# Second attention of a three-block layer stack: the score product with the compressed keys issued first instead of last

## The chip, the cores and the metric

The kernel runs on one core of a Trainium2 chip. The metric is the device time of one execution in microseconds (us). Lower is better.

## The reference, cut to what matters

The reference applies three blocks to a sequence of 512 tokens of width 1024. The change touches the attention inside the second block. It has 16 heads of width 64 in 4 key groups, and each query attends three key sets: 31 compressed keys (each made from 32 tokens), the selected keys (8 of 8 blocks are selected at this length, so all keys up to the query), and a window of 512 keys. Each set has a softmax of its own, and the three results are added with gates.

```python
def block_fn(args):
    ci, qb, gb = args
    ...
    s = jnp.einsum('bgnqd,bgkd->bgnqk', qb, k_cmp).astype(jnp.float32) * scale \
        - slopes[:, :, None, None] * d_c.astype(jnp.float32)
    p_cmp = masked_softmax(s, d_c >= 0)
    o_cmp = jnp.einsum('bgnqk,bgkd->bgnqd', p_cmp.astype(v_cmp.dtype), v_cmp)
    ...
    s = jnp.einsum('bgnqd,bgqkld->bgnqkl', qb, kg).astype(jnp.float32) * scale \
        - slopes[:, :, None, None, None] * d_s.astype(jnp.float32)
    ...
    s = jnp.einsum('bgnqd,bgkd->bgnqk', qb, kwb).astype(jnp.float32) * scale \
        - slopes[:, :, None, None] * d_w.astype(jnp.float32)
    ...
    g = jax.nn.sigmoid(gb)
    return g[..., 0:1] * o_cmp + g[..., 1:2] * o_slc + g[..., 2:3] * o_win
```

## The kernel before, in words

All arrays stand transposed, with features on the 128 partitions and the 512 tokens along the free axis. Weights stream through a ring of eight 512 KB slots. GpSimd splits each weight tile into a high and a low part (L288, L290), and TensorE multiplies by three products (`three`, L298, L299, L300), so a tile takes 24 matmuls of 128x512 (`tile_columns`).

The second attention stands in `hybrid_block`, as one stage between two projection stages. It runs over 64 steps (`NU`): eight head pairs `p`, in each pair two heads (`off` 0 or 64, the partitions that hold the head), in each head four query tiles `i` of 128 queries. `unit(n)` gives these. In a step with query tile `i` the causal width is `w = 128 * (i + 1)`: 128, 256, 384 or 512 keys. The order of TensorE's work is written out by hand. Step `n` has:

1. the transposes of the probabilities of step `n` (L1356 for the compressed keys, L1359 for the others), after a wait on VectorE (`p_done`) and on ScalarE (`pt_done`);
2. `qk(n + 2)`, the three score products of the step after next, after a wait on `qk_free` (VectorE has read the scores before);
3. one weight tile of a projection that has nothing to do with the attention (`tile_columns` on bank 7, 24 matmuls), which covers the softmax of other steps;
4. in the last step of a pair, the products with the values (L1374, L1377, L1383).

The three products of `qk` have 64 contraction rows each. `rows` are the 64 partitions that hold the head's queries in `qt`, and `others` the other 64, where a copy `qs` of the queries lies. The selected-key product (L1331, bank 0) and the compressed-key product (L1334, bank 2) contract over `rows`, and the window product (L1332, bank 1) over `others`. The operands are plain 32-bit floats. The last of the three raises `qk_done`. VectorE waits for it in `front(n)` (L1484), adds the position bias to the three score tiles (L1484, L1486, L1488), takes maxima (L1492, L1494); ScalarE takes exponentials (L1397); `back(n)` on VectorE scales them (L1501, L1505) and raises `p_done`. The queue of VectorE holds `front(n + 2)` and then `back(n + 1)` in step `n`.

```python
nc.tensor.matmul(psum[:, 0, 0:w], q, ks[rows, p // 4, 0:w], start=True, stop=True)
nc.tensor.matmul(psum[:, 1, 0:w], qs[p % 2][others, i * P:(i + 1) * P], kw[others, p // 4, 0:w],
                 start=True, stop=True)
nc.tensor.matmul(psum[:, 2, 0:N_CMP], q, kcmp[rows, g * N_CMP:(g + 1) * N_CMP], start=True,
                 stop=True).then_inc(qk_done, 1)
```

The first attention (in `first_block`) has a similar `qk`: one product of 512 keys on `rows` (L851), then two of 128 keys on `others` (L854). It isn't touched, and the prediction reads it for comparison.

Of the kernel before, what the change touches and what calls it, by code (L numbers as in the profile page):

```python
# [33 lines left out]
N_CMP = 31  # L34
# [86 lines left out]
def build(nc, d, out_t):  # L121
# [3 lines left out]
    with ctx:  # L125
# [42 lines left out]
        psum = ctx.enter_context(nc.psum_tensor("psum", [P, 8, S], F32))  # L168
# [12 lines left out]
        def tiles(t0, n):  # L181

            return arena[:, t0 * S:(t0 + n) * S].rearrange("p (k n) -> p k n", n=S)
# [30 lines left out]
        def bank_take(pe, b):  # L214

            if bk_uses[b]:
                pe.wait_ge(bk_free[b], bk_uses[b])
            bk_uses[b] += 1
# [83 lines left out]
        def tile_columns(pe, t, bank, hi, lo, k0=0, n_k=KT, lo_sem=None, kept=None):  # L302

            pe.wait_ge(w_split, split_no[t] + 1)
            w_hi, w_lo = parts_of(t)
            if k0 == 0:
                bank_take(pe, bank)
            for k in range(KT):
                if lo_sem is not None:
                    pe.wait_ge(lo_sem, k0 + k + 1)  # L310
                if kept is not None and k == KT - 1:
                    pe.wait_ge(*kept)
                last = three(psum[:, bank], w_hi[:, k], w_lo[:, k], hi[k0 + k], lo[k0 + k],
                             k0 + k == 0, k0 + k == n_k - 1)
            last.then_inc(w_used, 1 if kept is None else 2)
# [152 lines left out]
        def mod_group(pe, t0, vec, bank):  # L468

            bank_take(pe, bank)  # L470
            for q in range(4):
                t = t0 + q
                pe.wait_ge(w_in[t % RING], 16 * (t // RING + 1))
                for kk in range(2):
                    k = 2 * q + kk
                    last = strip_product(vec, k, bank, wide(t % RING)[:, kk])
                last.then_inc(w_used, 1)
# [16 lines left out]
        def mod_turn_in(pe, n, row, area, row_in, turned):  # L494

            pe.wait_ge(row_in, n + 1)
            for m in range(4):
                last = nc.tensor.matmul(area[:, 2 * m:2 * m + 2], row[:, m * P:(m + 1) * P], ccol("strips", 0, 2),
                                        start=True, stop=True, skip_group_check=True)
            last.then_inc(turned, 1)  # L500
# [539 lines left out]
        def hybrid_block(block, squared, summed_k):  # L1040
# [44 lines left out]
            ks, kw = tiles(48, 2), tiles(50, 2)  # L1085
# [4 lines left out]
            kcmp = arena[:, 58 * S:58 * S + 124]  # L1090
# [20 lines left out]
            @block.sync  # L1111
            def _(sp):
                sp.dma_start(tiles(46, 1)[:, 0, 0:KT * 48], d["w_gl"]).then_inc(gl_w_in, 16)
                for i in range(2):
                    sp.dma_start(stack[i][:, 4], d["pos"][:, i * HS:(i + 1) * HS]).then_inc(pos_in, 16)
                load_tiles(sp, T0 + RING, P0 - T0)
# [190 lines left out]
            def kind_of(n):  # L1307
                return slots[n][0] if 0 <= n < NU and slots[n] else None

            def unit(n):  # L1310
                p, u = n // UN, n % UN
                g = 2 * (p // 4) + u // 4
                return p, HD * (u // 4), u % 4, g, 4 * g + p % 4

            @block.tensor
            def _(pe):
                def qk(n):
                    p, off, i, g, head = unit(n)
                    w, rows, others = P * (i + 1), slice(off, off + HD), slice(HD - off, P - off)
                    if n % UN == 0:  # L1320
                        pe.wait_ge(qs_in, 32 * (p + 1))
                    if n % UN == 0 and p:
                        pe.wait_ge(q_in, p)
                    if n == 0:
                        pe.wait_ge(cmp_in, 1)
                        for b in range(3):
                            bank_take(pe, b)
                    if n >= 1:
                        pe.wait_ge(qk_free, n)
                    q = qt[rows, p % 2, i * P:(i + 1) * P]  # L1330
                    nc.tensor.matmul(psum[:, 0, 0:w], q, ks[rows, p // 4, 0:w], start=True, stop=True)  # L1331
                    nc.tensor.matmul(psum[:, 1, 0:w], qs[p % 2][others, i * P:(i + 1) * P], kw[others, p // 4, 0:w],  # L1332
                                     start=True, stop=True)
                    nc.tensor.matmul(psum[:, 2, 0:N_CMP], q, kcmp[rows, g * N_CMP:(g + 1) * N_CMP], start=True,  # L1334
                                     stop=True).then_inc(qk_done, 1)
                qk(0)
                pe.wait_ge(v_in, 1)
                qk(1)
                pe.wait_ge(gl_in, 1)
                for j in range(4):  # L1340
                    last = nc.tensor.transpose(psum[:, 3, 48 * j:48 * (j + 1)], gate_rows[:, j * P:(j + 1) * P],
                                               ident[0:48, 0:48])
                last.then_inc(gl_turned, 1)
                tile_columns(pe, at["z", 0], 7, h_hi, h_lo)
                for b in range(3, 7):
                    bank_take(pe, b)
                for n in range(NU):
                    p, off, i, g, head = unit(n)
                    job = slots[n]
                    w = P * (i + 1)  # L1350
                    pe.wait_ge(p_done, n + 1)
                    if n >= 1:
                        pe.wait_ge(pt_done, n)
                    if kind_of(n - 1) == "mod":
                        mod_turn_in(pe, mod_no[slots[n - 1]], row, mod_area, row_in, turned)
                    nc.tensor.transpose(psum[0:N_CMP, 3, 0:P], score[n % 3][:, 0:N_CMP], ident)  # L1356
                    for c in range(2 * (i + 1)):
                        to = c if c <= i else 3 * i + 2 - c
                        last = nc.tensor.transpose(psum[:, 4 + to // 4, (to % 4) * P:(to % 4 + 1) * P],  # L1359
                                                   score[n % 3][:, 32 + c * P:32 + (c + 1) * P], ident)  # L1360
                    last.then_inc(tr_done, 1)
                    if n + 2 < NU:
                        qk(n + 2)
                    if kind_of(n) == "mod":
                        mod_group(pe, at[job], c3, 7)
                    else:
                        tile_columns(pe, at[job], 7, h_hi, h_lo)
                    pe.wait_ge(pt_done, n + 1)
                    if n % UN < 7:
                        continue  # L1370
                    if p:
                        pe.wait_ge(gate_done, p)
                    g_a, g_b = g - 1, g
                    nc.tensor.matmul(psum[0:HD, 6], vcmp[:, HD * g_a:HD * g_b], prob_c, start=True, stop=False,  # L1374
                                     skip_group_check=True)
                    for part in range(2):
                        nc.tensor.matmul(psum[HD:P, 6, 256 * part:256 * (part + 1)], vcmp[:, HD * g_b:HD * (g_b + 1)],  # L1377
                                         prob_b[part], start=(part == 0), stop=False, skip_group_check=True)
                    for c in range(4):
                        for kind, first in ((0, 4 * c), (1, 16 - 3 * c)):  # L1380
                            for half, to in ((0, g_a), (1, g_b)):
                                v_c = 256 * kind + HD * to
                                last = nc.tensor.matmul(  # L1383
                                    psum[HD * half:HD * (half + 1), 6, c * P:].rearrange("p (b n) -> p b n", n=P),
                                    v_all[:, c, v_c:v_c + HD], prob_ts[half][:, first:first + 4 - c], start=False,
                                    stop=(c == 3 and kind == 1), skip_group_check=True)
                    last.then_inc(pv_done, 1)
                tile_columns(pe, P0, 1, h_hi, h_lo)
# [1990 lines left out]
```

## Time and profile before

| | us |
|---|---|
| median of 3 runs | 3259.0 |
| lowest and highest run | 3258.58, 3260.05 |
| profiled execution, span from first to last instruction | 3263.3 |
| TensorE matmul busy, share of the span | 3163.4, 97% |
| TensorE weight loads busy | 2468.3, 76% |
| VectorE, ScalarE, GpSimd busy | 1637.6, 1051.9, 1575.7 |
| second attention, first score product to last | 1145.8 to 1621.7 |

Of the profiled execution the span is the only time there is, and it stands 4.3 us above the median of the runs. "PE" in the rows is TensorE's matmuls and "PEld" its weight loads, which can run beside the matmuls. A matmul's start is measured and its end is modelled, so starts are what is read here: from the start of one to the start of the next is the time that it really held the array. Each score product leaves two loads and two matmuls in the trace (two passes). A time in square brackets is how long the engine was idle before the row.

### The profile page before, as it was taken

The page shows a single profiled execution, that of the slowest core. Times are in us where ns is not written, and L with a number is a line of the kernel's source. Part 1 is how long each engine was busy: PE and PEld are TensorE (multiplying, and loading weights), DVE is VectorE, ACT ScalarE, POOL GpSimd, SP SyncE. Part 2 cuts the span into 40 slices and gives each one's busy share as a digit, 9 for nine tenths or more (in the row PEclk, how much of TensorE's full clock was granted, in tenths as well). Part 3 has the DMA queues.
Part 4 walks back from the last instruction along what each step waited for, and adds up shares of the span by engine and source line. Part 5 has one row for each costly group of instructions (what it writes and reads, how often), then busy time and mean ns, then how long its engine had stood idle before and what let it go on. Part 6 is the DMA issues. An engine that isn't in the chain of part 4 may idle for free. (4 is left out here: it accounts for less than half of the span.)

```text
span 3263.3 us, 40931 instructions
## 1 busy us (share of the span) xinstructions
PE 3163.4 (97%) x15066; PEld 2468.3 (76%) x15066; DVE 1637.6 (50%) x2750; ACT 1051.9 (32%) x2027; POOL 1575.7 (48%) x891
## 2 busy tenths in 40 slices
PE   8999999999999999999999999999998999999998
PEld 7887897777765877777778777776666876878886
DVE  4761103443444044545521344638888897657731
ACT  2110203333334144444430223646666201321111
POOL 6665564344332534434467765720002464656664
PEclk9999999999999999999999999999999999999999
DMA  4233222322234322222346543322212221222221
GB/s 163 97 102 116 104 97 68 107 91 89 106 110 168 102 96 78 100 94 84 101 165 219 181 149 115 104 84 75 78 67 78 75 93 65 91 78 97 97 97 58
DMA packets 97688, 337.84 MB, mean 104 GB/s; under 512 B 10737, under 2 KB 12785, under 8 KB 97362
## 3 DMA queue, kind: packets, MB, share of 16 engines
q1 hardware_dynamic: 89568, 319.77, 28.4%
q10 hardware_dynamic: 7234, 12.98, 1.2%
q0 software_dynamic: 688, 2.49, 0.3%
q8 instruction: 120, 1.97, 0.2%
q14 instruction: 78, 0.64, 0.1%
HBM read 310.03 MB, written 22.54 MB: 102 GB/s over the span
## 5 line engine op out<-in xcount | busy, mean ns | idle before, releaser
L298 PE MATMUL psum<-arena_r,arena_r 128*128 128x512 f32 (+1 forms) x3096 | 1221.4, 395 | 26.1 <-DVE arena_r L609 8.4
L300 PE MATMUL psum<-arena_r,ring_r 128*128 128x512 f32 (+1 forms) x3216 | 1246.6, 388 | 0.0
L288 POOL TENSOR_SCALAR arena_r<-ring 128x1024 fp32r<-128x1024 f32 x431 | 462.7, 1073 | 1579.1 <-PE psum L300 1064.2
L299 PE MATMUL psum<-arena_r,arena_r 128*128 128x512 f32 (+1 forms) x3096 | 1197.7, 387 | 0.0
L290 POOL TENSOR_TENSOR ring_r<-ring,arena_r 128x1024 fp32r<-128x1024 f32 x431 | 1060.7, 2461 | 75.8 <-issue 43.4
L298 PEld LDWEIGHTS psum<-arena_r,arena_r 128*128 128x128 f32 x3096 | 585.1, 189 | 180.4 <-issue 50.8
L300 PEld LDWEIGHTS psum<-arena_r,ring_r 128*128 128x128 f32 x3216 | 609.0, 189 | 124.8
L299 PEld LDWEIGHTS psum<-arena_r,arena_r 128*128 128x128 f32 x3096 | 585.1, 189 | 117.3 <-issue 4.4
L930 DVE SCALAR_TENSOR_TENSOR arena<-arena,con,psum 128x512 f32<-128x512 f32 x64 | 47.9, 748 | 405.5 <-PE psum L854 405.5
L2883 DVE SCALAR_TENSOR_TENSOR psum<-arena,par,psum 128x512 f32<-128x512 f32 x215 | 152.0, 752 | 9.3 <-issue 0.5
L1484 DVE SCALAR_TENSOR_TENSOR arena<-arena,con,psum 128x128 f32<-128x128 f32 (+1 forms) x64 | 35.0, 548 | 227.3 <-PE psum L1334 227.3
L1397 ACT ACTIVATE arena<-arena,small 128x31 f32<-128x31 f32 (+2 forms) x192 | 90.5, 472 | 103.8 <-DVE small L1494 102.2
L2284 PE MATMUL psum<-arena,ring 128*128 128x512 f32 x256 | 114.9, 593 | 0.8 <-ACT arena L2122 0.8
L985 ACT ACTIVATE arena<-arena,small 128x768 f32<-128x768 f32 x64 | 60.1, 939 | 165.6 <-DVE small L938 165.6
L2308 PEld LDWEIGHTS psum<-arena 128*128 128x128 f32 x512 | 67.4, 198 | 57.7 <-DVEq L2568 42.7
L2308 PE MATMUL psum<-arena 128*128 128x128 f32 x512 | 73.2, 288 | 32.1 <-DVEq L2568 30.7
L3078 DVE SCALAR_TENSOR_TENSOR psum<-arena,par,psum 128x512 f32<-128x512 f32 x132 | 93.3, 753 | 5.5 <-issue 0.5
L2396 ACT ACTIVATE arena<-arena 128x1024 f32<-128x1024 f32 x56 | 59.2, 1058 | 110.0 <-DVEq L2554 108.8
L2284 PEld LDWEIGHTS psum<-arena,ring 128*128 128x128 f32 x256 | 46.8, 190 | 50.9 <-issue 50.9
L624 DVE TENSOR_TENSOR arena<-arena 128x527 f32<-128x527 f32 (+3 forms) x40 | 58.4, 1459 | 50.6 <-ACTq L588 42.4
L1505 DVE TENSOR_SCALAR arena<-arena,small 128x31 f32<-128x31 f32 (+2 forms) x192 | 76.0, 452 | 5.1
L730 PE MATMUL psum<-arena_r,arena_r 128*128 128x512 f32 x192 | 76.1, 396 | 1.3 <-DVE arena_r L433 1.3
(421 smaller groups left out, 4118.3 us busy)
## 6 DMA issues: line engine op xcount, KB each, us to landing
ring<-in_weights SPq DMA_DIRECT2D x535, 512.0 KB, 3.3
ring_r<-half_store SPq DMA_DIRECT2D x32, 512.0 KB, 3.3
half_store<-arena_r SPq DMA_DIRECT2D x16, 512.0 KB, 4.7
half_store<-ring_r SPq DMA_DIRECT2D x16, 512.0 KB, 5.2
gate_store<-arena ACTq DMA_DIRECT2D x14, 256.0 KB, 3.9
arena<-in_x_t SPq DMA_DIRECT2D x8, 256.0 KB, 4.9
arena<-arena ACTq DMA_DIRECT2D x16, 128.0 KB, 3.5
arena<-gate_store ACTq DMA_DIRECT2D x1, 2048.0 KB, 9.8
```

The source lines that it names most:

```text
L288: nc.gpsimd.tensor_scalar(hi_part(t), src, 1.0, 1.0, ALU.mult, ALU.mult)
L290: nc.gpsimd.tensor_tensor(lo_part(t), src, hi_part(t).bitcast(F32), ALU.subtract)
L298: nc.tensor.matmul(out, w_hi, a_hi, start=start, stop=False)
L299: nc.tensor.matmul(out, w_hi, a_lo, start=False, stop=False)
L300: return nc.tensor.matmul(out, w_lo, a_hi, start=False, stop=stop)
L730: nc.tensor.matmul(psum[:, b], a_hi, w_hi[:, kk], start=(k == 0), stop=False)
L1397: nc.scalar.activation(score[b][:, lo:hi], score[b][:, lo:hi], ACT.Exp, bias=nmax[b][:, c:c + 1], accum_out=rsum[b][:, c:c + 1])
L1505: last = nc.vector.tensor_scalar(score[b][:, lo:hi], score[b][:, lo:hi], rinv[b][:, c:c + 1], gate, ALU.mult, ALU.mult)
L2284: last = nc.tensor.matmul(psum[:, b], slot(t % RING)[:, k], hn[:, k], start=(k == 0), stop=(k == KT - 1))
L2308: last = nc.tensor.matmul(psum[:, b, chunk(c)], lev[(s + 1) % 3][:, 0, chunk(c)], rhs, start=True, stop=True)
L2883: nc.vector.scalar_tensor_tensor(cv[:, m] if t == last_even else acc[t % 2], u[:, t:t + S], tap_w(t, m), acc[t % 2], ALU.mult, ALU.add)
L3078: nc.vector.scalar_tensor_tensor(out, src, w_t, a, ALU.mult, ALU.add)
```

## The change

In `qk` the compressed-key product moves from third to first place, the selected-key product from first to third; the window product stays second. The selected-key product now raises `qk_done`. Operands, banks, waits and counts stay as they were. Lines after L1331 move on by one, so that L1331, L1332, L1334 become L1335, L1333, L1331.

```diff
                     q = qt[rows, p % 2, i * P:(i + 1) * P]
-                    nc.tensor.matmul(psum[:, 0, 0:w], q, ks[rows, p // 4, 0:w], start=True, stop=True)
+                    nc.tensor.matmul(psum[:, 2, 0:N_CMP], q, kcmp[rows, g * N_CMP:(g + 1) * N_CMP], start=True,
+                                     stop=True)
                     nc.tensor.matmul(psum[:, 1, 0:w], qs[p % 2][others, i * P:(i + 1) * P], kw[others, p // 4, 0:w],
                                      start=True, stop=True)
-                    nc.tensor.matmul(psum[:, 2, 0:N_CMP], q, kcmp[rows, g * N_CMP:(g + 1) * N_CMP], start=True,
+                    nc.tensor.matmul(psum[:, 0, 0:w], q, ks[rows, p // 4, 0:w], start=True,
                                      stop=True).then_inc(qk_done, 1)
```

On TensorE's queue, in step 1 of the second attention (the transposes of step 1, then `qk(3)` with 512 keys, then the weight tile), the order differs so, with before as - and the change as +:

```order
-L1356 MATMUL psum<-con,arena 31x128
-L1359 MATMUL psum<-con,arena 128x128 x4
-L1331 MATMUL psum<-arena 128x512
-L1332 MATMUL psum<-arena 128x512
-L1334 MATMUL psum<-arena 128x31
+L1357 MATMUL psum<-con,arena 31x128
+L1360 MATMUL psum<-con,arena 128x128 x4
+L1331 MATMUL psum<-arena 128x31
+L1333 MATMUL psum<-arena 128x512
+L1335 MATMUL psum<-arena 128x512
 L298 MATMUL psum<-arena_r_1_58,arena_r_2_215 128x512
```

The transposes only change their line numbers; the 31-column product stands ahead of the two 512-column ones, and the weight tile now follows a 512-column product.

Ahead of the steps, TensorE's queue holds `qk(0)` and `qk(1)` (128 and 256 keys) and the gates' turn (L1341, now L1342):

```order
-L1331 MATMUL psum<-arena 128x128
-L1332 MATMUL psum<-arena 128x128
-L1334 MATMUL psum<-arena 128x31
-L1331 MATMUL psum<-arena 128x256
-L1332 MATMUL psum<-arena 128x256
-L1334 MATMUL psum<-arena 128x31
-L1341 MATMUL psum<-con,arena 128x48 x4
+L1331 MATMUL psum<-arena 128x31
+L1333 MATMUL psum<-arena 128x128
+L1335 MATMUL psum<-arena 128x128
+L1331 MATMUL psum<-arena 128x31
```

The same exchange is made here, and nothing else on any engine changes its place.

## Rows read from the trace of the kernel before

**Rows 1.** The page: span, busy time by engine, and granted clock in 40 slices.

```profile
span 3263.3 us, 40931 instructions
PE 3163.4 (97%) x15066; PEld 2468.3 (76%) x15066; DVE 1637.6 (50%) x2750; ACT 1051.9 (32%) x2027; POOL 1575.7 (48%) x891
PEclk9999999999999999999999999999999999999999
```

**Rows 2.** Waits of PE in 1140 to 1650 us, and busy time from 1150.

```profile
PE psum L1331 <- DVE arena L1488: 0.9, 1, 0.9
...
1150.00:1640.00 490.00, 489.89 (x2574) 374.39 (x2573) 248.13 (x622) 223.00 (x659) 206.82 (x120) 1.00 0.28 93
```

**Rows 3.** By source line: loads and matmuls of L1334; who waits for it.

```profile
L1334 PEld LDWEIGHTS psum<-arena x128: 187/187/188, 1145.8 to 1621.7; 64*128 64x128 f32 x128
L1334 PE MATMUL psum<-arena x128: 188/232/272, 1145.9 to 1621.7; 64*128 64x31 f32 x128
  DVE arena L1484: 227.3, 64
```

**Rows 4.** Timeline of PE, one step of 512 keys (start, us, what).

```profile
1408.21 0.69 PE L1331 MATMUL psum<-arena 64*128 64x512 f32 x1
1408.22 0.69 PE L1332 MATMUL psum<-arena 64*128 64x512 f32 x1
1408.75 0.59 PE L1331 MATMUL psum<-arena 64*128 64x512 f32 x1
1408.75 0.59 PE L1332 MATMUL psum<-arena 64*128 64x512 f32 x1
1409.17 0.30 PE L1334 MATMUL psum<-arena 64*128 64x31 f32 x2
1409.40 0.50 PE L298 MATMUL psum<-arena_r,arena_r 128*128 128x512 f32 x1
```

**Rows 5.** Timeline of PEld (weight loads), the same step.

```profile
1408.32 0.19 PEld L1331 LDWEIGHTS psum<-arena 64*128 64x128 f32 x1
1408.75 0.19 PEld L1334 LDWEIGHTS psum<-arena 64*128 64x128 f32 x1 [0.23 <-issue]
...
1409.18 0.19 PEld L1334 LDWEIGHTS psum<-arena 64*128 64x128 f32 x1 [0.24 <-issue]
1409.40 0.19 PEld L298 LDWEIGHTS psum<-arena_r,arena_r 128*128 128x128 f32 x1
```

**Rows 6.** Timeline of PE, one step of 128 keys.

```profile
1381.47 0.37 PE L1331 MATMUL psum<-arena 64*128 64x128 f32 x1
...
1382.03 0.50 PE L298 MATMUL psum<-arena_r,arena_r 128*128 128x512 f32 x1
```

**Rows 7.** Timeline of PEld, eight transposes' loads in a row.

```profile
1387.60 0.90 PEld L1359 LDWEIGHTS psum<-con,arena 128*128 128x128 f32 x8
```

**Rows 8.** Timeline of PE, from full-array matmuls to the first value product.

```profile
1394.56 0.39 PE L299 MATMUL psum<-arena_r,arena_r 128*128 128x512 f32 x1
1394.79 0.39 PE L300 MATMUL psum<-arena_r,ring_r 128*128 128x512 f32 x1
1395.11 0.64 PE L1374 MATMUL psum<-arena 31*64 31x512 f32 x1
```

**Rows 9.** First attention, one step: timeline of PE, and of PEld.

```profile
698.89 0.69 PE L851 MATMUL psum<-arena 64*128 64x512 f32 x1
698.89 0.71 PE L854 MATMUL psum<-arena 64*128 64x128 f32 x4
699.42 0.59 PE L851 MATMUL psum<-arena 64*128 64x512 f32 x1
...
699.00 0.41 PEld L854 LDWEIGHTS psum<-arena 64*128 64x128 f32 x3
```

**Rows 10.** DVE after that 512-key step's scores, and PEld's next step.

```profile
1409.51 0.75 DVE L1484 SCALAR_TENSOR_TENSOR arena<-arena,con,psum 128x512 f32<-128x512 f32 x1 [3.87 <-PE psum L1334]
...
1412.64 1.07 DVE L1505 TENSOR_SCALAR arena<-arena,small 128x31 f32<-128x31 f32 x3
...
1414.76 0.11 PEld L1356 LDWEIGHTS psum<-con,arena 128*31 128x31 f32 x1
```

**Rows 11.** Waits of PE from 1640 us to the end, longest first.

```profile
PE psum L2308 <- DVEq L2568: 30.7, 15, 5.0
PE psum L298 <- DVEq L2982: 4.5, 1, 4.5
```

## The prediction

> **What bounds the kernel now.** The page comes first: matmuls are busy 97% of a span of 3263.3 us, and the granted clock stays in its highest tenth in all 40 slices [rows 1]. The question is then whether TensorE ever stands still where the change is. Its waits in the stage of the second attention are one wait of 0.9 us, ahead of the very first steps, and from 1150 to 1640 us it is busy 489.89 of 490.00 us at a granted clock of 1.00, the 2.4 GHz level [rows 2]. So each ns that a step takes on TensorE's queue is a ns of the stage. VectorE spends 227.3 us of the stage waiting for the score products [rows 3]: it is ahead, not behind. What a step costs is thus read from TensorE's starts alone, in the timelines of one step.
>
> **How three score products share the array now.** In a step of 512 keys the first passes of the selected (L1331) and window (L1332) products start at 1408.21 and 1408.22, the second passes both at 1408.75, the two compressed passes (L1334) from 1409.17, the weight tile at 1409.40 [rows 4]. Four things follow.
> - The two row groups work at the same time: the window product, on the other 64 rows, costs nothing here.
> - A pass of 512 columns streams for 0.42 us (1408.75 to 1409.17), about 0.43 if a step of 512 keys, 1.19 us, is compared with one of 128, 1382.03 - 1381.47 = 0.56 us: 0.63 us for two passes of 384 columns more, or 0.105 us per pass and 128 columns [rows 4, 6]. A pass of 31 columns is then 0.42 x 31/512 = 0.026 us.
> - A load of 128 columns holds the loader for about 0.109 us: eight in a row take 0.90 us, of which the last is 0.14, so (0.90 - 0.14)/7 [rows 7]; the loads of this step also stand 0.11 apart at its head (1408.21 to 1408.32) [rows 4, 5].
> - One row group holds one more set of weights beside the one in use. The compressed product's first load starts at 1408.75, as the second selected pass takes over, and hides under its 0.42 us. Its second load can start only when the first compressed pass takes over, at 1409.18, and the pass before it lasts only 0.026 us, so this load lies open [rows 5].
>
> Between the end of the last score pass and the next full-array load there is a drain. From the last L300 at 1394.79 to the value product at 1395.11 are 0.32 us, of which a 512-column product of that kind takes 0.23 (1394.56 to 1394.79): 0.09 us [rows 8].
>
> The sum for the selected and compressed row group before: open load 0.109, two passes 0.86, open load 0.109, last small pass 0.026, drain 0.09, together 1.19 us. The trace has 1409.40 - 1408.21 = 1.19 [rows 4].
>
> **The change part by part.** Nothing is added or removed: 64 compressed products (128 passes [rows 3]) move ahead of 64 selected ones. No DMA, no other queue, no wait moves; the wait on `qk_free` now stands on the compressed product, which changes nothing, as it is long satisfied. What changes is which loads are covered.
> - First compressed load: covered before by a long pass, now at the head of the group and open: it takes the place of the selected product's first load. No difference in that place, 0.109 both ways.
> - Second compressed load: open before, open now (the pass above it lasts 0.026).
> - Selected product's first load: it can start when the second compressed pass takes over, and only 0.026 us of streaming lies above it. This is a third open load, +0.109.
> - Second selected load: under the first selected pass, covered as before.
> - The small pass at the tail, 0.026 before the drain, is now hidden under a load: -0.026.
> - Window product: it starts beside the first compressed pass, ends after 0.109 + 0.86 = 0.97 us, and the selected product ends at 3 x 0.109 + 0.86 = 1.19. The other group is done 0.2 us earlier and costs nothing.
> - Drain: it followed both 31-column and 512-column products at about 0.09, so no difference.
>
> A step of `qk` becomes 3 x 0.109 + 0.86 + 0.09 = 1.28 us instead of 1.19, by the terms +0.109 - 0.026 = **+0.082 us**, the same for all four widths, since both open loads and small passes are independent of `w`. For 64 products: 64 x 0.082 = +5.2 us.
>
> I considered whether VectorE can turn this into more or less. `qk_done` comes 0.08 us later after the transposes, but the weight tile behind it starts 0.08 us later too. VectorE starts at 1409.51, ends its scaling at 1412.64 + 1.07 = 1413.71, and TensorE takes up the next step at 1414.76 [rows 10], some 1.0 us later. This distance stays, because both its ends move together. What is late next would be the weight tile, the transposes and so on, the same amount each step. Behind the stage TensorE waits for little: 30.7 us in 15 waits for VectorE in the last third, then 4.5 and less [rows 11]; those are chains that start from TensorE's own products and move along with it. I take none of the 5.2 us back, and at most a us or two if a wait for GpSimd's weight split shrinks.
>
> Bounds of the one price that the trace doesn't show in this place, a long product's load behind two short passes: above, the loads do not start until the short pass in front of them has ended, two times 0.026 more, 0.134 us a step, +8.6 us. Below, the third load is hidden after all and only the tail's small pass goes, -0.026 us a step, -1.7 us. I take 0.082, as the row nearest to it is the tail of the step itself, where exactly such a load behind a 31-column pass lies open [rows 5], and as the first attention's loads in one row group also follow at (0.41 - 0.19)/2 = 0.11 us [rows 9].
>
> Against the span of the profiled execution this is 3263.3 + 5.2 = 3268.5. The median of the runs is 4.3 us below the span, so the median becomes 3259.0 + 5.2 = **3264.2 us**. That is +0.16%; a measurement of this kernel tells about 0.2%, or 6.5 us, from no change, so the forecast lies just inside it.
>
> **The rivals.**
> *A. Slower, clearly: the selected product can't overtake the window product.* In the new order the second window pass stands blocked ahead of the selected product in the queue, until the first window pass is done. If matmuls start strictly in queue order, the window's first pass starts with the second compressed one at 0.13 us, its second one at 0.13 + W (W the time of a pass: 0.107, 0.21, 0.32, 0.43), and the selected product not before. Against the 0.32 us of my sum this is 0, 0.02, 0.13 and 0.24 us later, 0.10 on average: 64 x (0.082 + 0.10) = +11.6 us, 3270.6. It decides from 384 keys up. Against it: the first window pass starts at 1408.22 though the second selected pass, ahead of it in the queue, starts at 1408.75 [rows 4]; and in the first attention four passes of L854 start from 698.89 within 0.71 us, all ahead of L851's second pass in time (their last start is about 699.33, 0.71 less some 0.27 of a pass) while behind it in the queue [rows 9]. The Trainium skill's page "TensorE: Matmul & The Clock Gate" (Part 3, on what overlaps) states that matmuls start and end strictly in program order, without reordering; by that rule this rival would be right. The two rows contradict it at least for two passes of 32-bit products in different row groups. Chance 0.07.
>
> *B. No difference: the compressed load was never hidden.* Were every load of one row group open in either order, both orders would sum to the same, and the time would be 3259.0. Against it: a load under the second selected pass at 1408.75, and 1409.17 - 1408.75 = 0.42 us from pass to pass, with no 0.109 in it [rows 4, 5]. The same page of the Trainium skill says that a load overlaps a matmul in flight only if the row group differs; that rule gives this rival, and the trace disagrees with it. Chance 0.05.
>
> *C. Faster: the compressed product disappears beside the window product.* One would hope so from the look of it: the tail in which only 31 columns are worked on, 1409.40 - 1409.17 = 0.23 us less the drain 0.09, is gone, -0.14 us a step, 64 x 0.14 = -9.0 us, 3250.0. It needs a compressed product in a row group of its own, or loads faster than 0.109; it shares its rows with the longer chain. Chance 0.03.
>
> *D. Part of it is given back later*, by waits for other engines that shrink: 3261 to 3263. Little for it [rows 11]. Chance 0.05.
>
> **How the numbers follow.** My forecast keeps 0.80; 0.08 of it lies above 3265.5 (the side of the upper bound), 0.72 within 6.5 us. Slower by over 0.2%: 0.07 + 0.08 = 0.15. Faster: C, 0.03. Within: 0.72 + 0.05 + 0.05 = 0.82. The range goes from 3261.5, which takes in D, to 3267.6, the upper bound of the price (3259.0 + 8.6); A, B and C stay outside, and about 0.85 inside.
>
> **What would show it.** Right: in a 512-key step, from the first score load to the weight tile's first load 1.27 us instead of 1.19, in a 128-key step 0.64 instead of 0.56; the compressed passes start within 0.15 us of the head, the selected product's first load 0.22 us after it, its two matmul starts 0.43 apart after the load; the window passes start as before; no new wait of TensorE, and the span longer by 5 us. Wrong: a selected product that starts only after the window's first pass (A), a step of 1.19 (B), or one under 1.1 (C).

## The result, and the profile after

| | median us | lowest to highest | runs |
|---|---|---|---|
| before | 3259.4 | 3257.8 to 3265.6 | 9 |
| changed | 3269.1 | 3264.6 to 3272.2 | 9 |
| changed, second comparison | 3269.9 | 3265.8 to 3271.7 | 11 |
| before, second comparison | 3261.6 | 3257.5 to 3267.5 | 21 |

The ratio of the changed kernel to the one before, as the record gives it with its interval, is 1.0024 (95% interval 1.0015 to 1.0033) in the first comparison and 1.0022 (1.0013 to 1.0031) in the second. On 3259 us that is 7.8 and 7.2 us, with intervals from about 4.2 to 10.8. The medians of the table differ by a little more, 9.7 and 8.2 us. The change makes the kernel slower, by an amount at the edge of what the forecast called measurable. The forecast of +5.2 us lies inside both intervals, in their lower part. The ratio on the 3259.0 us that the forecast started from gives 3266.8, inside the range of 3261.5 to 3267.6; the plain median of 3269.1 lies above it.

The page of the changed kernel shows next to nothing of this, since the span of one profiled execution scatters by some us:

```profile
span 3264.8 us, 40931 instructions
PE 3165.6 (97%) x15066; PEld 2458.8 (75%) x15066; DVE 1640.4 (50%) x2750; ACT 1051.9 (32%) x2027; POOL 1575.0 (48%) x891
```

The waits of TensorE in the attention stage are the same single wait of 0.9 us as in [rows 2]:

```profile
PE psum L1331 <- DVE arena L1489: 0.9, 1, 0.9
```

The busy time of the stretch that [rows 2] has, in the changed kernel, is again 489.89 of 490.00 us, but with 2552 matmuls in it instead of 2574. The engine is as busy and gets less far.

```profile
1150.00:1640.00 490.00, 489.89 (x2552) 362.85 (x2551) 246.40 (x621) 221.50 (x656) 203.96 (x119) 1.00 0.29 92
```

The same 512-key step as in [rows 4], on TensorE (start, us, what):

```profile
1410.33 0.29 PE L1331 MATMUL psum<-arena 64*128 64x31 f32 x1
1410.33 0.69 PE L1333 MATMUL psum<-arena 64*128 64x512 f32 x1
1410.46 0.27 PE L1331 MATMUL psum<-arena 64*128 64x31 f32 x1
1410.57 0.67 PE L1335 MATMUL psum<-arena 64*128 64x512 f32 x1
1410.87 0.59 PE L1333 MATMUL psum<-arena 64*128 64x512 f32 x1
1411.08 0.59 PE L1335 MATMUL psum<-arena 64*128 64x512 f32 x1
1411.60 0.50 PE L298 MATMUL psum<-arena_r,arena_r 128*128 128x512 f32 x1
```

and its weight loads, to be held against [rows 5]:

```profile
1410.32 0.18 PEld L1331 LDWEIGHTS psum<-arena 64*128 64x128 f32 x1 [0.17 <-issue]
...
1410.43 0.19 PEld L1331 LDWEIGHTS psum<-arena 64*128 64x128 f32 x1
...
1410.54 0.30 PEld L1335 LDWEIGHTS psum<-arena 64*128 64x128 f32 x2
1411.60 0.19 PEld L298 LDWEIGHTS psum<-arena_r,arena_r 128*128 128x128 f32 x1 [0.76 <-issue]
```

The reader sees three loads of the same row group in a row, at 1410.32, 1410.43 and 1410.54: two compressed and the first selected one, each 0.11 us after the other, with only 31-column passes to cover them. By an estimate from these rows the first selected pass can start to stream at about 1410.54 + 0.11 = 1410.65, though its record starts at 1410.57. The second starts at 1411.08, 0.43 later. From head to weight tile are 1411.60 - 1410.32 = 1.28 us; before it was 1.19 [rows 4].

How much the whole stage grew is read from the first and last start of the compressed transposes, in all 64 steps of each kernel. Between them lie 62 of the 64 score groups. Before:

```profile
L1356 PE MATMUL psum<-con,arena x64: 271/271/297, 1153.7 to 1634.1; 128*31 128x128 f32 x64
```

and in the changed kernel:

```profile
L1357 PE MATMUL psum<-con,arena x64: 271/271/297, 1153.2 to 1638.5; 128*31 128x128 f32 x64
```

480.4 us before, 485.3 after (and 485.4, from 1155.5 to 1640.9, in a second profile of the changed kernel): +5.0 us for 62 groups, 0.08 us each. From the last transposes to the end of the span are 1629.2 us before and 1626.3 us after, and up to the first ones 1153.7 and 1153.2. So the stage lengthened by what the forecast said, and the parts that the change doesn't touch came out 3.4 us shorter in this execution.

That last part isn't an effect of the change. The granted clock falls to the 1.2 GHz level for short stretches (it is 0.50 from 1067 to 1073 us in the kernel before), in stages before and after this one, and not in the same ones in each execution. One such place is 1070 to 1090 us. Here it is in the kernel before, in the changed kernel, and in the changed kernel run once more:

```profile
1070.00:1090.00 20.00, 20.00 (x82) 16.34 (x81) 0.00 (x0) 3.63 (x9) 14.26 (x9) 0.91 0.29 93
```

```profile
1070.00:1090.00 20.00, 20.00 (x89) 16.53 (x89) 0.12 (x2) 3.63 (x9) 17.07 (x10) 1.00 0.34 111
```

```profile
1070.00:1090.00 20.00, 20.00 (x79) 16.28 (x79) 0.00 (x0) 3.63 (x9) 14.61 (x9) 0.88 0.21 69
```

With a clock of 0.91, 1.00 and 0.88 the same 20 us of full work hold 82, 89 and 79 matmuls, and the last two are one and the same kernel. The stage of the attention is at 1.00 in all three, so it is compared without this scatter.

The clock also bears on the totals. Most runs have a mean granted clock on record, to three places. The kernel before has 3258.9 us on average at 0.993 (11 runs) and 3264.1 at 0.990 (16 runs), so 0.001 of mean clock goes with some 1.7 us. In the second comparison the changed kernel's runs have 0.9905 on average and those of the kernel before 0.9913. Runs of equal clock, taken from all comparisons, differ by less than the ratios say: at 0.991 3268.5 us (11 runs) against 3262.7 (10 runs), which is 5.8 more; at 0.990 3270.5 (6 runs) against 3264.1 (16 runs), 6.5 more.

### The profile page after: what moved, and what is told of

Same layout as the page of the kernel before. It is cut to its first block and busy times, and to the rows that moved or that the text cites. A ratio compares the mean times of both kernels' runs of the same rounds, so it can differ in the third digit from the quotient of the medians.

```text
span 3264.8 us, 40931 instructions
## 1 busy us (share of the span) xinstructions
PE 3165.6 (97%) x15066; PEld 2458.8 (75%) x15066; DVE 1640.4 (50%) x2750; ACT 1051.9 (32%) x2027; POOL 1575.0 (48%) x891
## 5 line engine op out<-in xcount | busy, mean ns | idle before, releaser
L2309 PE MATMUL psum<-arena 128*128 128x128 f32 x512 | 72.4, 286 | 32.1 <-DVEq L2569 30.7
```

Of the source, the lines that this page charges most:

```text
L2309: last = nc.tensor.matmul(psum[:, b, chunk(c)], lev[(s + 1) % 3][:, 0, chunk(c)], rhs, start=True, stop=True)
```

## The experiments

Two theories stood against each other from the start. Theory 1 is that of the prediction: in a row group a weight load is hidden only under the pass in front of it in the same group, and groups run side by side, also past blocked work in the queue. The other is strict queue order, or that the place in the queue decides. Theories 2 and 3 in the texts below concern the 2 to 2.6 us by which both ratios exceed the 5.2 of the steps. The edits are shown in short, some of them in words, and three dots mark what is left out.

### The changed kernel once more

No edit.

> The changed kernel once more, with more rounds. Theory 1 (one more open weight load per step and nothing else): 5.2 us over the kernel before, ratio 1.0016, and the stretch from the first score load to the weight tile's first load 1.275 us with 512 keys and 0.64 with 128. The surplus of the first comparison (ratio 1.0024, that is 7.8 us) is then scatter from the short stretches at half clock in other stages. Theory 2 (a second cost outside the score products): the ratio stays at 1.0024 or more, with 1.0016 outside its interval.

Measured: 3269.9 us, ratio 1.0022 (1.0013 to 1.0031); steps of 1.28 and 0.64 us again, stage 485.4 us. The interval still holds both 1.0016 and 1.0024; the two don't come apart.

### The compressed product four times as wide, 124 columns instead of 31, in either place

The multiplication takes in the compressed keys of all four groups, and VectorE reads the columns that it read before:

```diff
-nc.tensor.matmul(psum[:, 2, 0:N_CMP], q, kcmp[rows, g * N_CMP:(g + 1) * N_CMP], start=True, stop=True)
+nc.tensor.matmul(psum[:, 2, 0:4 * N_CMP], q, kcmp[rows, 0:4 * N_CMP], start=True, stop=True)
...
-slope, psum[:, 2, 0:N_CMP], ALU.mult,
+slope, psum[:, 2, g * N_CMP:(g + 1) * N_CMP], ALU.mult,
```

First place (as in the changed kernel):

> As the changed kernel (compressed product first), but it multiplies all four groups' compressed keys, 124 columns instead of 31, of which VectorE reads its 31. Theory 1: the loads behind the two compressed passes are hidden under 0.103 us of passes each, so the wider product is nearly free: 512-key step 1.275 us, 128-key step 0.64, as with 31 columns. Rival (the compressed passes cost by their columns): 2 x 0.078 us more a step, 1.43 and 0.79.

Last place (as before):

> As the kernel before (compressed product last), with 124 columns instead of 31. Theory 1: the first wide pass is as long as the load behind it and hides it, the second lies open: one 0.078 us more than before, 1.27 us with 512 keys and 0.635 with 128, about the same as the wide product in first place; the advantage of the last place is gone. Rival (the last place is better by itself, for instance because the drain or the semaphore comes cheaper behind a small product): still 0.08 us under the wide product in first place, 1.19 and 0.56.

The 512-key step with the wide product first:

```profile
1413.03 0.37 PE L1331 MATMUL psum<-arena 64*128 64x124 f32 x1
1413.04 0.69 PE L1332 MATMUL psum<-arena 64*128 64x512 f32 x1
1413.24 0.27 PE L1331 MATMUL psum<-arena 64*128 64x124 f32 x1
...
1414.31 0.50 PE L298 MATMUL psum<-arena_r,arena_r 128*128 128x512 f32 x1
```

and with the wide product last:

```profile
1410.79 0.69 PE L1331 MATMUL psum<-arena 64*128 64x512 f32 x1
...
1411.75 0.38 PE L1334 MATMUL psum<-arena 64*128 64x124 f32 x2
1412.06 0.50 PE L298 MATMUL psum<-arena_r,arena_r 128*128 128x512 f32 x1
```

1.28 us and 1.27 us. In first place four times the columns cost nothing: 1.28 with 31 and with 124. In last place they cost 0.08 us, and the advantage of the last place is used up. It is thus not the place that is cheap, nor the drain or the semaphore behind a small product, but the small pass at the end: with it last, the load behind a long pass is hidden. One run each gave 3270.0 and 3268.0 us, which is too few to compare totals by.

### Selected, compressed, window: second in the queue, still second in its row group

```diff
 selected product (rows)
+compressed product (rows)
 window product (others)
-compressed product (rows)
```

> Order selected, compressed, window; the compressed product second in the queue but behind the selected one in its row group. Theory 1 (what counts is the order inside the row group, and the window's passes overtake blocked ones): as the kernel before, 1.19 us with 512 keys and 0.56 with 128. Rival A of the prediction (matmuls start strictly in queue order): the window product would start only with the second compressed pass, after 0.99 us, and the step would be 1.9 us or more with 512 keys.

```profile
1407.71 0.69 PE L1331 MATMUL psum<-arena 64*128 64x512 f32 x1
1407.72 0.69 PE L1334 MATMUL psum<-arena 64*128 64x512 f32 x1
...
1408.67 0.30 PE L1332 MATMUL psum<-arena 64*128 64x31 f32 x2
1408.90 0.50 PE L298 MATMUL psum<-arena_r,arena_r 128*128 128x512 f32 x1
```

1.19 us, as in the kernel before. The window product (here L1334) starts 0.01 us after the head, though both compressed passes (L1332, from 1408.67) stand ahead of it in the queue. The one run took 3262.7 us, against 3261.9 for the one run of the kernel before beside it.

### Compressed, selected, window: first in its row group, window last

```diff
-selected product (rows)
-window product (others)
 compressed product (rows)
+selected product (rows)
+window product (others)
```

> Order compressed, selected, window; the compressed product first in its row group, as in the changed kernel, and the window product last. Theory 1: 1.275 us with 512 keys and 0.64 with 128, as the changed kernel; the window's first pass starts within 0.01 us of the head although three passes stand ahead of it in the queue. Rival A (queue order): the window's first pass starts only with the second selected one, 0.75 us after the head, and the step is 1.7 us or more.

```profile
1415.18 0.29 PE L1331 MATMUL psum<-arena 64*128 64x31 f32 x1
1415.20 0.69 PE L1334 MATMUL psum<-arena 64*128 64x512 f32 x1
1415.32 0.27 PE L1331 MATMUL psum<-arena 64*128 64x31 f32 x1
1415.43 0.67 PE L1333 MATMUL psum<-arena 64*128 64x512 f32 x1
...
1416.46 0.50 PE L298 MATMUL psum<-arena_r,arena_r 128*128 128x512 f32 x1
```

1.28 us, and 3270.4 us in one run. The window's first pass, at 1415.20, has overtaken three passes that stand ahead of it and start at 1415.32, 1415.43 and later. A strict queue order of the starts is refuted by this run and the one above it.

The signal `qk_done`, which the window product raises here, did not overtake anything. VectorE's next row in this run is:

```profile
1416.58 0.75 DVE L1484 SCALAR_TENSOR_TENSOR arena<-arena,con,psum 128x512 f32<-128x512 f32 x1 [3.95 <-PE psum L1334]
```

The window's second pass started at 1415.73 and the selected one's at 1415.94. VectorE starts 0.64 us after the selected one, which is what it took in the changed kernel, where the selected product raises the signal (1411.71 - 1411.08 = 0.63), and 0.85 after the window one. In the run above it, VectorE starts at 1409.03, 0.36 us after the compressed passes, as in the kernel before (1409.51 - 1409.17 = 0.34). So passes of another row group start early, but in these two orders the signal on the last product of the queue came about as late as if the product of the other row group ahead of it had raised it, and not when its own product was done.

### The compressed product in the window's row group, second in the queue

`qs` has the queries and `kcmp` the compressed keys on all 128 partitions, so it can move over. The order is selected, compressed, window, as two sections above:

```diff
-nc.tensor.matmul(psum[:, 2, 0:N_CMP], q, kcmp[rows, g * N_CMP:(g + 1) * N_CMP], start=True, stop=True)
+nc.tensor.matmul(psum[:, 2, 0:N_CMP], qs[p % 2][others, i * P:(i + 1) * P],
+                 kcmp[others, g * N_CMP:(g + 1) * N_CMP], start=True, stop=True)
```

> Order selected, compressed, window, with the compressed product moved to the row group of the window product (the copy of the queries there, and the copy of the compressed keys), in front of it. Theory 1: now the window's group has the third open load: 1.275 us with 512 keys and 0.64 with 128, although the compressed product stands at the same place in the queue as in the run with all three as before in their groups. Rival (the place in the queue decides, not the row group): the same as that run, 1.19 and 0.56.

```profile
1413.75 0.69 PE L1331 MATMUL psum<-arena 64*128 64x512 f32 x1
1413.76 0.40 PE L1332 MATMUL psum<-arena 64*128 64x31 f32 x2
1414.01 0.67 PE L1334 MATMUL psum<-arena 64*128 64x512 f32 x1
1414.29 0.59 PE L1331 MATMUL psum<-arena 64*128 64x512 f32 x1
1414.52 0.59 PE L1334 MATMUL psum<-arena 64*128 64x512 f32 x1
1415.04 0.50 PE L298 MATMUL psum<-arena_r,arena_r 128*128 128x512 f32 x1
```

1.29 us. At the same place in the queue the compressed product costs nothing behind the selected one in its row group, and 0.10 us in front of the window one in the other. It is the order inside the row group that decides. The step is 0.01 us longer than the changed kernel's; the longer chain here starts with the second row, 0.01 us after the head. The one run took 3270.9 us.

### The compressed product twice

```diff
+nc.tensor.matmul(psum[:, 2, 0:N_CMP], q, kcmp[rows, g * N_CMP:(g + 1) * N_CMP], start=True, stop=True)
 nc.tensor.matmul(psum[:, 2, 0:N_CMP], q, kcmp[rows, g * N_CMP:(g + 1) * N_CMP], start=True, stop=True)
```

> The changed kernel with the compressed product issued twice in front (the second writes the same values again): two more loads behind passes of 31 columns. Theory 1: 2 x 0.109 us more a step than the changed kernel, 1.49 us with 512 keys and 0.86 with 128; in all 64 x (0.083 + 0.218) = 19.3 us over the kernel before, ratio 1.0059. Rival (only the first open load counts, later ones are hidden by the window product in the other row group): steps of 1.28 and 0.64, ratio 1.0016.

```profile
1421.19 0.29 PE L1331 MATMUL psum<-arena 64*128 64x31 f32 x1
...
1421.32 0.27 PE L1331 MATMUL psum<-arena 64*128 64x31 f32 x1
1421.43 0.38 PE L1333 MATMUL psum<-arena 64*128 64x31 f32 x2
1421.65 0.67 PE L1337 MATMUL psum<-arena 64*128 64x512 f32 x1
...
1422.68 0.50 PE L298 MATMUL psum<-arena_r,arena_r 128*128 128x512 f32 x1
```

1.49 us with 512 keys. The stage, from the first compressed transposes to the last, is 499.6 us (1156.5 to 1656.1), 19.3 more than before for 62 groups, 0.31 each where 0.30 was expected. The timed median is 3282.5 us (5 runs), the ratio 1.0063 (1.0050 to 1.0075), that is +20.5 us where 19.3 was expected. So each open load comes out in the total at about its price in the step, also when four of them follow the first, and the window product in the other group hides none of it.

### Controls

> The kernel before, unchanged, run as if it were a change. Theory 1 (the surplus of the first two comparisons, 7.2 and 7.8 us where the steps give 5.2, is scatter): a ratio within 0.0009 of 1, and a profile whose attention stage is 480.3 us from the first transpose to the last, while the stages before and after it scatter by some 3 us. Theory 3 (a kernel run second comes out slower by some 2 us however it is built): a ratio of about 1.0006.

Measured: ratio 1.0000 (0.9991 to 1.0009), and transposes from 1153.6 to 1633.9 us:

```profile
L1356 PE MATMUL psum<-con,arena x64: 271/271/297, 1153.6 to 1633.9; 128*31 128x128 f32 x64
```

> Order selected, compressed, window, timed. Theory 1: the steps take as long as before, so the time is that of before, ratio within 0.0009 of 1. Theory 2 (a second cost outside the score products that comes with any reordering of the three): some 2 us more, ratio 1.0007.

Measured: ratio 1.0002 (0.9993 to 1.0012), 11 runs, and a stage of 480.4 us (1151.1 to 1631.5). Neither shows a further cost, though 1.0006 and 1.0007 lie inside the two intervals.

### A version with the compressed keys beside the selected ones

If what costs is a load with nothing long in front of it, the cure is to have fewer products. Here the 31 compressed keys of a group stand directly ahead of its selected keys in memory (`kk`, 543 columns for each pair of groups; the tiles behind it move up by 64 columns). One product then gives both scores up to 384 keys. With 512 keys 543 columns don't fit one bank, so there are two products of 287 and 256 columns, and VectorE reads the selected scores from two banks in one instruction.

```diff
+n_a = N_CMP + (w if w < S else S // 2)
 window product
-nc.tensor.matmul(psum[:, 0, 0:w], q, ks[rows, p // 4, 0:w], start=True, stop=True)
-compressed product
+last = nc.tensor.matmul(psum[:, 0, 0:n_a], q, kk[rows, p // 4][:, 0:n_a], start=True, stop=True)
+if w == S:
+    last = nc.tensor.matmul(psum[:, 2, N_CMP:n_a], q, kk[rows, p // 4][:, n_a:N_CMP + S], start=True, stop=True)
+last.then_inc(qk_done, 1)
```

> The compressed keys stand in memory directly ahead of the selected keys, so that one product gives both (159, 287 and 415 columns with 128, 256 and 384 keys); with 512 keys two products of 287 and 256 columns. The window product is issued first. Theory 1 (a load costs 0.109 us where nothing long stands in front of it in its row group): with up to 384 keys the head is one open load, two passes with 31 columns more, and the drain, 0.11 us less than before in 48 steps; with 512 keys no open load but the first, 0.085 us less in 16 steps; together -6.6 us, 0.2% under the kernel before, about 3252.7; steps of 0.45 us (128 keys) and 1.11 us (512 keys). Rival (the compressed product's cost is its own work, not its loads): the steps stay at 0.56 and 1.19 and the time at that of before.

A step of 128 keys, then one of 512:

```profile
1415.22 0.37 PE L1340 MATMUL psum<-arena 64*128 64x128 f32 x1
1415.22 0.40 PE L1342 MATMUL psum<-arena 64*128 64x159 f32 x1
...
1415.46 0.30 PE L1342 MATMUL psum<-arena 64*128 64x159 f32 x1
1415.69 0.50 PE L298 MATMUL psum<-arena_r,arena_r 128*128 128x512 f32 x1
```

```profile
1407.67 0.75 PE L1342 MATMUL psum<-arena 64*128 64x287 f32 x2
...
1408.26 0.59 PE L1344 MATMUL psum<-arena 64*128 64x256 f32 x2
1408.79 0.50 PE L298 MATMUL psum<-arena_r,arena_r 128*128 128x512 f32 x1
```

0.47 and 1.12 us instead of 0.56 and 1.19: 0.09 and 0.07 us less. The transposes run from 1155.9 to 1631.4 us, a stage of 475.5 us, 4.9 less than before. The median is 3258.8 us (11 runs), against 3261.6 for the kernel before in the same comparison, ratio 0.9990 (0.9982 to 0.9999), and 3269.9 for the changed kernel. This version beats both, the kernel before by 3.3 us by the ratio and only just clear of the scatter. Among runs of equal granted clock the distance is larger: 3258.6 us (4 runs) against 3262.7 (10) at 0.991, and 3259.5 (5) against 3264.1 (16) at 0.990.

The expectation of 0.11 us less per step up to 384 keys, and with it the 3252.7 us, was wrong by an error in my sum. The tail that goes is the open load and one small pass, 0.109 + 0.026, but the 31 columns come back in both passes, 2 x 0.026. The net is 0.083, as measured on average (0.07 to 0.09).

## Why the prediction was right, point by point

- **TensorE bounds the stage, each ns of a step counts.** Right: 489.89 of 490.00 us busy and no new wait in the stage. The distance to VectorE stayed as said; it waits 3.95 us ahead of the scores of the changed 512-key step, where it was 3.87 [rows 10].

- **The step: +0.082 us, for all widths.** Right to the resolution of the rows: 1.19 to 1.28 us with 512 keys and, in the changed kernel below, 1418.67 - 1418.03 = 0.64 against 0.56 with 128 [rows 6]. The groups of 256 and 384 keys went from 0.77 to 0.85 and from 0.98 to 1.06 us in the same two traces. The three open loads are 0.11 us apart, the drain behind the 512-column pass is unchanged.

```profile
1418.03 0.29 PE L1331 MATMUL psum<-arena 64*128 64x31 f32 x1
...
1418.67 0.50 PE L298 MATMUL psum<-arena_r,arena_r 128*128 128x512 f32 x1
```

- **64 times that, +5.2 us, with nothing taken back.** The stage shows +5.0 for 62 groups. The totals say +7.8 and +7.2, with 5.2 inside both intervals, in the first by a hair (1.0016 against 1.0015). Outside the stage, profiled spans of unchanged code scatter more than the 2 us in question, so they show neither a further cost nor its absence. A surplus of 0.7 to 2.6 us stands in every timed variant but the control (changed +2.0 and +2.6 over 5.2, doubled +1.2 over 19.3, the middle order +0.7 over 0, the joined version about +1.6 over its -4.9). Each alone is inside its interval. For the changed kernel about half of the surplus goes with the granted clock: at equal clock it is 0.6 and 1.3 us instead of 2.0 and 2.6. Whether the changed kernel's slightly lower clock is chance, and whether a small cost remains, stays open; no run separates it.
- **The bounds.** The upper one, loads that wait until the small pass has ended (0.134 us a step), is refuted: the third load starts 0.22 us after the head, not 0.27. The lower one, a hidden third load, would have made the step 1.16 us, and it is 1.28.
- **What the 0.109 us are.** The prediction calls them the load. The loader's rows, 0.11 apart wherever no long pass lies between them, fit that. But each score pass in these runs brings a load of its own with 128 columns, so no run tells the load from another fixed time of that size between two passes of one row group.
- **Rival A, queue order.** Refuted by the order with the window product last, and by the changed kernel's steps, where the selected product's first pass starts at 1410.57, 0.30 us ahead of the window's second. Its total, 3270.6 or a ratio of 1.0036, lies outside both intervals, but not far. The Trainium skill's rule that matmuls start strictly in program order (page "TensorE: Matmul & The Clock Gate", Part 3) doesn't hold here: passes of one row group start ahead of as many as three earlier ones of the other.
- **Rival B, loads never hidden.** Refuted: the same three products in the same row groups take 1.28 us with the compressed one first and 1.19 with it last or in the middle, which they could not if every load were open, and the 93 further columns, 2 x 0.078 us of streaming, cost nothing in first place. The Trainium skill's sentence in that Part 3, that a load overlaps a matmul in flight only in another row group, fails with it: before, the first compressed load started at 1408.75 and lay under a selected pass of its own group, from whose start to the next pass it was 0.42 us with no 0.109 added [rows 4, 5].
- **Rival C, the compressed product vanishes beside the window one.** It didn't, and giving it the window's row group didn't either. What made the steps shorter, by 0.07 to 0.09 us and not by C's 0.14, was to have fewer loads, in the version with joined keys.
- **Rival D, part of it given back by shorter waits.** Not seen: TensorE's longest waits behind the stage are as long as before [rows 11], 30.7 us in 15 waits, then 4.5.

```profile
PE psum L2309 <- DVEq L2569: 30.7, 15, 5.0
```

- **The chances.** I gave 0.15 to a slowdown of over 0.2%. Both point values are just over it, at 0.24% and 0.22%, with intervals that reach below. The upper end of the range, 3267.6, was meant for an error in the step, 3.4 us above the forecast. The scatter of the medians was not in it: the kernel before has 3259.0 to 3261.9 us from one comparison to the next. I had taken three runs that agreed within 1.5 us as the scatter of this kernel. The step was forecast from rows and came out to 0.01 us; that the total by the ratio, 3266.8, fell inside so narrow a range was in part luck.

## What to carry to other kernels

In a group of small products that share array rows, look at what the loader can hide: each weight load needs a pass of about its own length (0.109 us here; a pass of 124 columns of 32-bit data was enough) directly in front of it on the same rows. Put the short product last, behind a long one; or better, put its operand beside that of the long product and save its loads, as the joined version does. Work in another row group needed no particular place in the queue in any of these orders.

## What the runs showed of the hardware that I had not expected

- How far work in one row group overtakes: the window's first pass started 0.01 to 0.02 us after the head from second and from last place of three products, and from third place of four in the run with the compressed product twice. The signal on a product that was done early still came after the work ahead of it in the queue.
- How constant the steps are and how little the total: the score groups' time repeats to 0.01 us between the profiles of one kernel, while runs of one unchanged kernel spread over 10 us (3257.5 to 3267.5). Much of that goes with the granted clock, which falls in different places outside this stage: 1.00 and 0.88 over the same 20 us in two executions of the changed kernel, and 3264.1 against 3258.9 us on average for runs of the kernel before with a mean clock of 0.990 and of 0.993. An effect of 5 us is seen in a stage's own rows sooner than in 20 runs.
